# Constant products on TensorE dropped at the post norms of a two-layer hybrid block

**Profiler page.** How to read it: one execution, slowest core, us unless ns; L and a number is a source line. 1 busy time by engine, 2 the same in 40 slices (tenths; PEclk the granted TensorE clock), 3 DMA queues, 4 the chain that set the end, 5 groups by cost and what they waited for, 6 DMA issues and landing times.

```text
span 2108.3 us, 27453 instructions
## 1 busy us (share of the span) xinstructions
PE 2060.9 (98%) x10168; PEld 1655.2 (79%) x10168; DVE 1047.6 (50%) x1725; ACT 877.5 (42%) x1221; POOL 922.0 (44%) x306
## 2 busy tenths in 40 slices
PE   8999999999999999999999998999999999999999
PEld 7875888888888775888888886777776887888887
DVE  5866152222237664332222248876589634464555
ACT  5345462223334445542322252265476444333332
POOL 5533444444455323545565467234222344344442
PEclk9999999999999999999999999999999999999999
DMA  5432123322224331233333224232211232332232
GB/s 184 153 110 81 60 81 100 99 99 86 95 90 144 125 91 59 62 100 100 100 99 100 91 82 140 86 90 90 80 61 61 100 100 81 100 99 90 89 99 80
DMA packets 120050, 202.29 MB, mean 96 GB/s; under 512 B 6544, under 2 KB 51856, under 8 KB 119696
## 3 DMA queue, kind: packets, MB, share of 16 engines
q1 hardware_dynamic: 112992, 189.12, 27.7%
q10 hardware_dynamic: 6960, 11.88, 2.0%
HBM read 189.44 MB, written 8.12 MB: 94 GB/s over the span
## 4 chain that ended last, share of the span: by engine, by line
PE 74%; issue 15%; DVE 5%; POOL 4%; ACT 1%; DMA 0%; ACTq 0%; DVEq 0%; POOLq 0%
PE bank L725 62%; PE bank L827 5%; POOL w_lo L530 3%; PE bank L836 1%; POOL sums L546 1%; PE bank L779 1%; PE bank L894 1%; PE bank L854 1%; PE bank L882 1%; PE bank L788 1%; POOL w_lo L522 0%; DVE w L2402 0%; DVE pr L2063 0%; PE bank L1024 0%; PE bank L920 0%
## 5 line engine op out<-in xcount | busy, mean ns | idle before, releaser
L530 POOL TENSOR_TENSOR w_lo<-raw,w_hi 128x2048 fp32r<-128x2048 f32 (+1 forms) x167 | 741.8, 4442 | 1089.3 <-ACT w_hi L1396 1089.3
L725 PE MATMUL bank<-act_hi,w_hi 128*128 128x512 f32 x1424 | 567.0, 398 | 5.2 <-POOL w_lo L530 2.7
L725 PE MATMUL bank<-act_hi,w_lo 128*128 128x512 f32 x1424 | 556.2, 391 | 0.0
L725 PE MATMUL bank<-act_lo,w_hi 128*128 128x512 f32 x1424 | 556.0, 390 | 0.0
L1396 ACT ACTIVATE w_hi<-raw 128x2048 fp32r<-128x2048 f32 (+1 forms) x170 | 314.3, 1849 | 579.8 <-PE bank L725 526.5
L725 PEld LDWEIGHTS bank<-act_hi,w_hi 128*128 128x128 f32 x1424 | 268.3, 188 | 74.1 <-issue 12.7
L725 PEld LDWEIGHTS bank<-act_hi,w_lo 128*128 128x128 f32 x1424 | 268.0, 188 | 56.9
L725 PEld LDWEIGHTS bank<-act_lo,w_hi 128*128 128x128 f32 x1424 | 268.4, 189 | 54.8 <-issue 1.4
L725 PE MATMUL bank<-h_hi,w_hi 128*128 128x512 f32 x688 | 269.5, 392 | 0.4 <-DVE x L2576 0.4
L725 PE MATMUL bank<-h_lo,w_hi 128*128 128x512 f32 x688 | 267.8, 389 | 0.0
L725 PE MATMUL bank<-h_hi,w_lo 128*128 128x512 f32 x688 | 267.8, 389 | 0.0
(11 more groups left out here) (379 smaller groups left out, 2725.9 us busy)
## 6 DMA issues: line engine op xcount, KB each, us to landing
raw<-in_w_up SPq DMA_DIRECT2D x32, 1024.0 KB, 5.5
raw<-in_w_down SPq DMA_DIRECT2D x32, 1024.0 KB, 5.1
raw<-in_w_in SPq DMA_DIRECT2D x26, 1024.0 KB, 5.1
raw<-in_w_up SPq DMA_DIRECT2D x44, 512.0 KB, 4.6
raw<-in_w_in SPq DMA_DIRECT2D x28, 768.0 KB, 4.6
raw<-in_w_out SPq DMA_DIRECT2D x12, 1024.0 KB, 5.0
raw<-in_w_down SPq DMA_DIRECT2D x22, 512.0 KB, 4.2
raw<-in_w_attn_proj SPq DMA_DIRECT2D x4, 1024.0 KB, 5.1
```

The costliest lines, as they stand in the source:

```text
L530: pool.tensor_tensor(m.w_lo[slot][:, 0:n], m.raw[slot][:, 0:n], m.w_hi[slot][:, 0:n].bitcast(F32), ALU.subtract).then_inc(s["split_ready"], 1)
L725: mm = pe.matmul(o, ll if i == 2 else lh, rl if i == 1 else rh, start=first and n == 0, stop=last and n == len(steps) - 1)
```

**Starting point.**

| What | Value |
|---|---|
| Time, median of 3 (lowest to highest) | 2112.14 us (2110.24 to 2114.64) |
| Profiled execution: its time, its span | 2110.17 us, 2108.3 us |
| TensorE busy | 2060.9 us, 98% of the span |
| VectorE, ScalarE, GpSimd busy | 50%, 42%, 44% |
| Chain that ended last: TensorE | 74%, of which 62% at L725 |
| Mean granted clock of TensorE | 0.994 |
| L803 (the constant products), all four norms | 120 records from 255.2 to 1233.1 us |
| Granted clock, first post norm, by us from 258 | 1.00, 0.50, 0.50, 0.50, 0.79, 1.00 |
| The same, second post norm, by us from 619 | 1.00, 0.91, 0.50, 0.50, 0.50, 0.89, 1.00 |
| Granted clock, third post norm, 864 to 872 | 1.00 |
| Granted clock, fourth post norm, by 2 us from 1226 | 1.00, 0.60, 0.55, 1.00 |
| Granted clock by us from 1303 | 0.74, then 0.50 in each until 1313, 0.64, 1.00 |
| Starts of neighbouring L725 products, clock 1.00 | 1222.10 and 1222.33 us |
| Starts of neighbouring L725 products, clock 0.50 | 1309.44 and 1309.87 us |

**Task.**

```python
def rms_norm(x, g):
    xf = x.astype(jnp.float32)
    y = xf * lax.rsqrt(jnp.mean(xf * xf, axis=-1, keepdims=True) + EPS)
    return (y * g.astype(jnp.float32)).astype(x.dtype)

def hybrid_layer(x, ...):
    h = rms_norm(x, g_mix_pre)
    ...
    mix = jnp.concatenate([y_att, y_conv, y_ret], axis=-1) @ w_out
    x = x + rms_norm(mix, g_mix_post)
    h = rms_norm(x, g_mlp_pre)
    f = jnp.square(jax.nn.relu(h @ w_up)) @ w_down
    return x + rms_norm(f, g_mlp_post)
```

**Modification.** The three counts that `post_norm` hands to `busy` become zero. The third entry, 22 constant products at the very start of the program, stays. `busy(0)` still waits for bank 1 to be emptied, and issues nothing.

```diff
 MEAN_POST, ROOT_POST, MEAN_PRE, ROOT_PRE = 0, 4, 6, 6
 NEW = (5, 6, 7)
-BUSY = (1, 10, 22, 4)
+BUSY = (0, 0, 22, 0)
```

**Estimate beforehand.** The prediction took TensorE, busy 98% of the span, as the bound. Four norms lose 8 us to the low clock and 0.5 us is won: 2112.1 + 7.5 = 2119.6 us, range 2114.5 to 2123.5.

**Outcome.** Run time went up by 0.53%.

| | before | changed |
|---|---|---|
| Time, median of 5 (lowest to highest) | 2112.14 us (2110.24 to 2114.64) | 2122.29 us (2118.87 to 2124.02) |
| Ratio to before, 95% interval | | 1.0053 (1.0041 to 1.0064) |
| Profiled execution: span | 2108.3 us | 2120.5 us |
| Mean granted clock of TensorE | 0.994 | 0.986 |
| TensorE busy | 2060.9 us, 98% | 2056.4 us, 97% |

The kernel is 10.15 us slower by the medians. The 120 records of constants, 18.8 us of busy time, are gone, yet TensorE was busy only 4.5 us less in sum: its other products took longer, and so did the program.

A forecast was written before the change was run, and what follows sets the result against it.

The forecast's parts named there:

- the constants cost almost nothing where they stood: In the post norms: hardly any of some 4.8 us of constants in the first norm lies on the path.
- the clock would be low when the real products start, and how long: At L827 behind each norm: clock 0.50 for 3 to 6 us, losing 1.4 to 2.8 us, likely 2 us.
- nothing would absorb it: In the first group behind each norm TensorE is the limit, so the four norms' 8 us loss stays.
- 0.5 us would be saved inside the norms: Removing constants saves their delays: about 0.1 us at two norms' mean columns, 0.2 us overrun in the second; 0.5 us in all.
- The other way out: Clock recovers within a microsecond of the first real products, or doesn't fall: 2111.5 us; chance of faster 0.03.
- the rivals: Experiments' alternatives to the clock theory: early constants matter, not late; loss only in MLP norms; or constants spared a restart after idling.

The follow-up runs named there:

- the last set: The four experiment kernels run together on one chip with the unchanged kernel before, which took 2112.41 us there (29 runs, 2108.45 to 2118.80).

**Why the prediction was right, and where a step of it missed.**

**The main cause.** The first group of products behind each post norm (96 of them, L827) now starts at the low clock. With the constants gone, TensorE enters it at a granted clock of 0.50 (1.2 GHz) instead of 1.00. Its products then start 0.43 us apart instead of 0.23, until 3.7 to 5.4 us into the group. The four groups took 106.05 us in place of 97.53, 8.5 of the 12.2 us by which the profiled spans differ. With only the 10 constants behind the spread put back, every group took 24.4 us again and the kernel 2115.36 us, where the kernel before, run beside it, took 2112.41 us.

**That the constants cost almost nothing where they stood: right.** The first real product waits for VectorE's low part of the first block, and started 0.15 us behind its end in the first norm both before and after. The 4.8 us of constants that went from that norm were not on the path there. Only in the second norm did the constants overrun before: the first product started 0.37 us behind the low part, 0.22 us late, as the prediction had read.

**That the clock would be low when the real products start, and how long: right in mechanism, and in size within 7%, partly by luck.** The prediction took the low stretch of 3 to 6 us from the one place before where TensorE had idled 6.50 us (5.7 us there), and chose 2 us of loss a norm. The stretch lasted 4.7, 5.4, 3.7 and 4.4 us, and the losses were 2.19, 2.54, 1.75 and 2.04 us, 8.52 us against 8. Over all kernels traced, the groups without 128-column constants directly ahead of them lost between 1.4 and 2.7 us each, so one row from elsewhere in the program could not promise a mean close to 2. The Trainium skill, TensorE: Matmul & The Clock Gate, section "Wait — 56ns, not 53.3ns?", gives 426.7 ns from start to start for 512 columns at the low clock and 215.7 ns at the high one. The trace agrees with the first (0.43 us); the second is 0.23 us here, and the measurement decides.

**That nothing would absorb it: right.** Group and norm losses together, 12.05 us, reach the end almost whole (12.2 us).

**That 0.5 us would be saved inside the norms: wrong.** The norms, each taken from the last product ahead of the sums to the first product of the group, became longer, by 3.53 us in sum. Two terms failed. In the mix norms (1 and 3, behind `w_out`) the sums start 1.17 us behind the last product with or without constants, since they wait for ScalarE's last square (0.14 us behind its end in both kernels); nothing was to be had. In the MLP norms (2 and 4, behind `w_down`), where TensorE waits some 2 us for GpSimd's partial sums, the clock now falls among the column sums, 3.0 and 2.4 us behind the start of the last product, where it fell behind them, after 5.6 and 4.7 us, before. Most of the eight column sums, each two records, start 0.43 us apart instead of 0.22, and those norms grew by 1.74 and 1.69 us: 1.03 and 1.54 us in the sums, 0.16 and 0.15 us in their later start, and in norm 2 another 0.55 us, since its spread now also ran at half clock. The prediction had counted only the clock behind the spread. By its own kind of sum the right forecast was 8.5 + 3.5 = 12 us for this execution. The medians are only 10.15 us apart, as the profiled execution before was at the fast end (2110.17 us). Where in a norm the clock falls also moved the norms' part by some tenths of a us each: two MLP norms with all constants in place took 9.48 and 10.01 us in one trace and 9.47 us each in another.

**The other way out, a clock that recovers within a microsecond: excluded** by every group behind a norm without late constants, none under 25.77 us.

**Against the rivals.** With only the five constants ahead of the spread kept the kernel took 2119.08 us, where the kernel before, run beside it, took 2112.41 us; without constants at the mix norms alone it took 2115.98 us, and the groups behind these norms grew by 1.6 and 1.85 us while the others stayed at 24.39. With all constants cut to one column it took 2123.07 us, with TensorE busy from the spread to the first product and its clock at 0.50. Its groups took 105.45 us, like the 106.05 us of the changed kernel. So it is the clock and not a restart. The Trainium skill, TensorE: Matmul & The Clock Gate, section "What's actually happening", has a gate that passes a share of the pulses by how busy TensorE has been, with two states. The trace agrees on the two levels: whole windows show 0.50 or 1.00. In the one-column run a full busy row in the profile (2.00 of 2.00 us) stood beside a clock of 0.50.

**What stays open.** The gain of the early constants by themselves (3.0 us by the medians, 1.84 us in the norms of the profiles) is not told from none: the interval of the ratio without them is 0.9992 to 1.0019. The later part of the program also drops to 0.50 now and then, for 3.4 us from 1631 us in the profile before and from 1774 us in the changed one, where the code was not touched. The runs of the kernel before spread over 10.35 us in the last set (2108.45 to 2118.80 us); how much of that is the clock is not shown. So small terms were read from the norms and groups and not from the total. Each kernel has one profile, and why the clock falls a few us sooner or later from norm to norm stays open.

**What to carry to other kernels.**

Work that looks useless beside a full TensorE may be holding its clock: before it is removed, look at the granted clock in the microsecond in which the next real products start, with it and without. Dummy products in an unavoidable wait are free if they end before the wait does; here they did in three of four norms, and overran by 0.2 us in the other. In this kernel products of 128 columns brought the clock back and products of one column did not, and those directly ahead of the real work were worth most: 8.5 us in the groups. Count the kernel's own small products (sums, spreads) too, for they also slow down when the clock falls earlier.

**What the runs showed of the hardware that was not expected.**

- Products with one column, back to back with their weight loads, show TensorE 100% busy in the profile and left the granted clock at 0.50 (2.00 of 2.00 us in each window from 258 to 264 us). With 128 columns in the same places the clock was at 1.00 before the real products in all ten norms traced, but by as little as 0.15 us in one.
- Weight loads slow down with the clock: one load of the column sums shows 0.19 us at 1.00 and 0.33 us at 0.50. Pairs of one-column sums start 0.22 us apart at 1.00 and 0.43 us at 0.50, so even products with hardly a column to stream take twice the time.
- Where TensorE waits for GpSimd's sums with nothing before it, it starts a little later: 2.31 us behind the last product in both MLP norms of the changed kernel and the same with only the late constants, against 2.15 with the four constants ahead. In the kernel with one-column constants, where TensorE also had work there, it was 2.14 us. GpSimd ended its sums 2.05 us behind that product before and after. Why is not shown.
